# A hybrid decoder layer on Trainium2: the second weight sum of the two-unit pieces formed by an accumulating DMA

**Profiler page.** One profiled execution on the slowest core, in us unless ns is written; L12 is line 12 of the kernel. 1 busy time (PEld: TensorE's weight loads), 2 busy tenths in 40 slices (PEclk: granted clock), 3 DMA queues, 4 the chain that ended last, 5 costly groups with the idle time before them and its releaser, 6 DMA issues.

```text
span 1641.8 us, 20823 instructions
## 1 busy us (share of the span) xinstructions
PE 1592.5 (97%) x7858; PEld 1316.3 (80%) x7858; DVE 1092.7 (67%) x1320; ACT 790.1 (48%) x1048; POOL 158.3 (10%) x154
## 2 busy tenths in 40 slices
PE   6999999999999999999999999999999999999997
PEld 5888888887887887887887887888888778777885
DVE  5745745645646646556568758867677999888863
ACT  5434534435434444335335346556465845447442
POOL 4101001001001000010011011011010000001011
PEclk9999999999999999999999999999999999999999
DMA  8304314223223233133143337576566556775653
GB/s 261 78 26 115 84 38 129 57 76 90 77 57 99 73 77 96 51 89 83 51 113 101 137 136 210 192 192 220 140 189 187 196 196 209 202 217 112 196 116 52
DMA packets 192379, 206.19 MB, mean 126 GB/s; under 512 B 7491, under 2 KB 139846, under 8 KB 190726
## 3 DMA queue, kind: packets, MB, share of 16 engines
q1 hardware_dynamic: 176470, 161.69, 33.2%
q0 software_dynamic: 15856, 43.80, 11.2%
HBM read 180.28 MB, written 29.38 MB: 128 GB/s over the span
## 4 chain that ended last, share of the span: by engine, by line
PE 81%; issue 6%; DVE 5%; DMA 5%; ACT 2%; POOL 1%; SPq 0%; ACTq 0%; POOLq 0%; DVEq 0%
PE bank L740 14%; PE bank L744 14%; PE bank L742 14%; PE bank L1161 8%; PE bank L1163 8%; PE bank L1165 8%; PE bank L769 6%; DMA e_block<-branch_a 2%; PE bank L774 1%; DVE ring_lo L2117 1%; PE bank L930 1%; PE bank L946 1%; DMA operands<-branch_a 1%; ACT ring_hi L1520 1%; PE bank L940 1%
## 5 line engine op out<-in xcount | busy, mean ns | idle before, releaser
L740 PE MATMUL bank<-h_hi_r,w_hi 128*128 128x512 f32 x1008 | 421.5, 418 | 0.0
L744 PE MATMUL bank<-h_hi_r,w_raw_r 128*128 128x512 f32 x1008 | 396.9, 394 | 0.0
L742 PE MATMUL bank<-h_lo_r,w_hi 128*128 128x512 f32 x1008 | 394.1, 391 | 0.0
L2117 DVE TENSOR_TENSOR ring_lo<-operands,ring_hi 128x1024 fp32r<-128x1024 f32 x224 | 271.8, 1221 | 117.8 <-ACT ring_hi L1520 116.8
L1520 ACT ACTIVATE ring_hi<-operands 128x1024 fp32r<-128x1024 f32 x224 | 235.5, 1059 | 230.0 <-PE bank L1165 174.4
L744 PEld LDWEIGHTS bank<-h_hi_r,w_raw_r 128*128 128x128 f32 x1008 | 189.1, 188 | 43.0
L742 PEld LDWEIGHTS bank<-h_lo_r,w_hi 128*128 128x128 f32 x1008 | 190.3, 189 | 35.6 <-issue 1.7
L740 PEld LDWEIGHTS bank<-h_hi_r,w_hi 128*128 128x128 f32 x1008 | 189.9, 188 | 35.8 <-issue 1.7
L1161 PE MATMUL bank<-ring_hi,h_hi_r 128*128 128x512 f32 x480 | 190.6, 397 | 3.1 <-issue 3.1
L1163 PE MATMUL bank<-ring_lo,h_hi_r 128*128 128x512 f32 x480 | 189.4, 395 | 0.0
L1674 DVE TENSOR_TENSOR w_raw_r<-w_raw,w_hi 128x2048 fp32r<-128x2048 f32 x64 | 146.7, 2292 | 45.9 <-ACT w_hi L1219 44.7
(11 more groups left out here) (324 smaller groups left out, 2179.4 us busy)
## 6 DMA issues: line engine op xcount, KB each, us to landing
w_raw<-in_w_in_dram SPq DMA_DIRECT2D x64, 1024.0 KB, 6.0
operands<-in_w_in_dram SPq DMA_DIRECT2D x64, 512.0 KB, 4.7
operands<-in_w_o_dram SPq DMA_DIRECT2D x32, 512.0 KB, 4.9
operands<-in_w_in_dram POOLq DMA_DIRECT2D x16, 512.0 KB, 8.7
gates<-e_block POOLq DMA_DIRECT2D x16, 512.0 KB, 5.3
operands<-in_w_out_gdn_dram SPq DMA_DIRECT2D x16, 512.0 KB, 4.0
operands<-gates SPq DMA_DIRECT2D x16, 512.0 KB, 5.2
operands<-in_w_out_moba_dram SPq DMA_DIRECT2D x16, 512.0 KB, 4.6
```

What stands on the lines that cost most here:

```text
L740: pe.matmul(PJ[slot % 2][:], w_hi[slot % 2][:, c], h_hi[:, k, :], start=(k == 0), stop=False, skip_group_check=True)
L742: pe.matmul(PJ[slot % 2][:], w_hi[slot % 2][:, c], h_lo[:, k, :], start=False, stop=False, skip_group_check=True)
L744: mm = pe.matmul(PJ[slot % 2][:], w_lo[slot][:, c], h_hi[:, k, :], start=False, stop=(k == KT - 1), skip_group_check=True)
L2117: dve.tensor_tensor(ring_lo[:, n % RINGS, :], operand(q, p, j), ring_hi[:, n % RINGS, :].bitcast(F32), ALU.subtract).then_inc(s["op_lo"], 1)
```

**Starting point.**

- median of three runs: 1641.9 us
- the profiled execution: 1643.32 us, of which the span from the first to the last instruction is 1641.8 us
- TensorE busy: 1592.5 us, 97% of the span, 7858 matmuls
- VectorE busy: 1092.7 us, 67%
- ScalarE busy: 790.1 us, 48%
- POOL busy: 158.3 us, 10%
- chain that ended last: TensorE 81%, VectorE 5%, DMA 5%, ScalarE 2%
- accumulating DMAs of weights (line 691): 24 of 512 KB, all in four-unit pieces
- T2 by VectorE (line 2219): 8 additions, two in each two-unit piece

**Task.**

```python
h = rms_norm(x, norm_w)
proj = h @ w_in                       # q|k|v, z, beta, alpha of branch A; q|k|v, z of branch B; gates
oa = rms_norm(gated_delta_rule(...)) * silu(gdn_z)      # 8 heads of 128
ob = moba_attention(...) * silu(moba_z)                 # 8 heads of 128
y_gdn  = oa @ w_out_gdn               # 512 x 1024 by 1024 x 2048
y_moba = ob @ w_out_moba              # 512 x 1024 by 1024 x 2048
merged = sigmoid(g_gdn) * y_gdn + sigmoid(g_moba) * y_moba
x = x + merged @ w_o
```

**Patch.** In two-unit pieces T2 is now formed as in the others: POOL issues `add_22` for units 0 and 1 of every piece, `op_hi` at PS2 and `form_t4` wait for that DMA's semaphore `acc`, and `form_t2` is gone. The load of W22 by SP stays, since PS4 and T3 read it. The counts of sums formed (`t_base` and what follows it) are adapted.

```diff
 def t_base(q):
-    return sum((3 if ku(b) == 4 else 4) * ku(b) for b in range(q))
+    return sum(3 * ku(b) for b in range(q))
...
-def added(q):
-    return 16 * (sum(ku(b) == 4 for b in range(q)) + 1)
+def added(q, j):
+    return 16 * sum(j < ku(b) for b in range(q + 1))
...
                 if q == W0:
                     finish_block(q - 1, 3)
-                if ku(q) == 4:
-                    add_22(q, 0)
-                    add_22(q, 1)
+                add_22(q, 0)
+                add_22(q, 1)
                 if q > 0 and q != W0:
                     finish_block(q - 1, 3)
...
-                elif p == PS2 and ku(q) == 4:
-                    act.wait_ge(acc[j], added(q))
                 elif p == PS2:
-                    act.wait_ge(s["t_formed"], t2_formed(q, j))
+                    act.wait_ge(acc[j], added(q, j))
...
-            def form_t2(q, j):
-
-                dve.wait_ge(op_loaded[SLOT_A][2 + j], op_loads(q, 2 + j, SLOT_A))
-                dve.wait_ge(s["op_hi"], unit(q, PS1, j) + 1)
-                dve.wait_ge(s["t_formed"], t1_formed(q, j))
-                dve.tensor_tensor(ops[:, SLOT_A, j, :], ops[:, SLOT_A, j, :], ops[:, SLOT_A, 2 + j, :], ALU.add)\
-                    .then_inc(s["t_formed"], 1)
-
             def form_t4(q, j):
 
-                if ku(q) == 4:
-                    dve.wait_ge(acc[j], added(q))
-                else:
-                    dve.wait_ge(s["t_formed"], t2_formed(q, j))
+                dve.wait_ge(acc[j], added(q, j))
...
-                elif at < 4:
-                    form_t2(q, at - 2)
```

More of the change, by code:

```diff
@@ L81, in t_base, with t4_formed @@
 def t_base(q):
-    return sum((3 if ku(b) == 4 else 4) * ku(b) for b in range(q))
+    return sum(3 * ku(b) for b in range(q))
 def t1_formed(q, j):
     return t_base(q) + j + 1
-def t2_formed(q, j):
+def t4_formed(q, j):
     return t_base(q) + ku(q) + j + 1
-def t4_formed(q, j):
-    return t_base(q) + (1 if ku(q) == 4 else 2) * ku(q) + j + 1
 def t3_formed(q, j):
-    return t_base(q) + (2 if ku(q) == 4 else 3) * ku(q) + j + 1
-def added(q):
-    return 16 * (sum(ku(b) == 4 for b in range(q)) + 1)
+    return t_base(q) + 2 * ku(q) + j + 1
+def added(q, j):
+    return 16 * sum(j < ku(b) for b in range(q + 1))
 def op_loads(q, j, slot, nth=0):
```

**Predicted.** TensorE was taken to bound the whole kernel, but VectorE A1 and A2. 2.6 + 5.8 + 3.3 + 3.4 = 15.1 us on the profiled 1643.3 gave 1658.4, so 1657.0 us for the median; range 1647 to 1666.

**Effect.** The kernel now needs 1.4% more time.

The changed kernel takes 1664.5 us (median of four runs, 1662.3 to 1665.8) against 1641.9 us: a ratio of 1.0137 with a 95% interval of 1.0122 to 1.0151, so 22.6 us slower. The forecast was 1657.0 us in a range of 1647 to 1666. The profiled execution after took 1665.7 us, 22.4 more than that of before.

The account below looks back on a forecast made before the run.

Parts of the forecast that it names:

- A1, +2.6: First two-unit piece: second accumulate lands at 1304.9 against the rounding at 1302.32, delaying it 2.6 us (bounds +1.8, +5.2).
- A2 and B1, +5.8: Second and third two-unit pieces: +3.1 us each from late accumulates, less 0.4 us of TensorE's slack (bounds 2.4, 9.2).
- landing of 7.4 us: A2 and B1: time to landing taken for the second of two accumulates that came together.
- B2, +3.3: Last two-unit piece: a turned block's copy on ScalarE stands behind the late accumulate, delaying TensorE's turns 3.3 us.
- The clock, +3.4: TensorE's new waits in B1 and B2: two more drops of the granted clock, 1.7 us each (bounds 0, 5.1).
- chain through ScalarE's copy-out: At PS2: ScalarE rounds unit 1, then copies P11 out of PSUM; only then may TensorE start.
- landings like a plain store: Rival, second DMA of A1, A2 and B1: lands in 2.9 us, so not slower, 1641 us; chance 0.07.
- estimate of 3.2 us: Rule for a 512 KB DMA: 2.0 us plus bytes over 436 GB/s; about no change; forecast took the rows instead.
- Taken up by waits that exist: Rival: A1's, B2's and the clock's delays go into TensorE's existing waits, 5.8 us left, 1648 us; chance 0.10.
- Worse: Rival, all four pieces: second accumulates land in 10.0 us, A2 also pays a clock drop; 26.9 us, 1669; chance 0.07.
- 3.5 us for A1: The worse rival's extra in A1, for a second accumulate landing in 10.0 us.

Follow-up runs that it names:

- e7: Kernel before with the second sum by DMA in A1 alone, VectorE forming it in the other pieces; 1643.7 us, ratio 1.0018.
- e9: Changed kernel with POOL's stores and SP's second gate load in A2 and B1 held until both accumulates landed; 1656.9 us, ratio 1.0104.
- e8: Kernel before with the second sum by DMA in B2 alone, VectorE forming it in the other pieces; 1649.3 us, ratio 1.0051.
- e1: Changed kernel with the copy of P11 out of PSUM moved between the two roundings of PS2; 1660.2 us, ratio 1.0112.
- e2: Kernel before, VectorE still forming the sums, with the copy of P11 moved between the two roundings of PS2; 1641.9 us, ratio 1.0005.
- e11: Changed kernel with T3 formed earlier, where VectorE waits for the accumulates, the copy of P11 left in place; 1661.5 us, ratio 1.0121.
- e5: Changed kernel with the copy of P11 between PS2's roundings and T3 formed where VectorE waits for the accumulates; 1651.7 us, ratio 1.0058.
- e3: Changed kernel with plain DMAs in place of the eight accumulating ones, the addition of T1 left out; 1652.1 us, ratio 1.0075.
- e6: Changed kernel with POOL's stores in A2 and B1 issued only after both accumulates landed, SP's loads unchanged; 1662.9 us, ratio 1.0131.

**Why the prediction was right, and where its sum was off.**

It had the direction and the mechanism: the first rounding of PS2 waits 6.0 to 7.8 us for the DMA in A1, A2 and B1, TensorE waits before PS2, a turn in B2 waits for ScalarE, and the delay doesn't shrink from piece to piece. Term by term, against the 22.2 us of the stretch:

- **A1, +2.6.** The wait grew from 3.69 to 6.14, +2.45; the second accumulate landed in 6.3 us (6.5 taken). Right. (That e7 measures +2.4 in all is no second proof: there the wait, a longer stretch at the lower clock and the shorter wait at A2's start come together.)
- **A2 and B1, +5.8.** TensorE idles 4.03 + 5.82 there, less 0.92 that the wait at A2's start is shorter: +8.9. The term that was too small is the landing of 7.4 us for the second of two; the measured landings are 9.7 and 10.6. It came from a pair that had a store of POOL beside it but, unlike those in A2 and B1, no load of SP. That load's issue stands in the trace of before (second gate loads at 1347.9 and 1387.1) and was never placed beside the new DMA; the sum put what the extra transfers and SP's loads do to each other at nothing. e9 points at the load from the other side: without it the landings are 7.7 and 7.4, though single ones came as early with it.
- **B2, +3.3.** Idle time at the turns grew from 1.94 + 0.92 + 1.19 = 4.05 (the first is shown below, the others are in the earlier trace rows) to 2.96 + 3.76 = 6.72, +2.7. By idle time right, down to the turn that waits for ScalarE; in e8 the clock there costs about as much again.
- **The clock, +3.4.** Measured +8.25, the largest miss. The step counted drops: two more, each as dear as the one seen, 1.7 us. The stretch has six instead of two: those of A1 and of A2's start as before, and four new ones, in A2 (3.4 us), in B1 (6.7) and at the two waits of B2 (3.4 and 3.3); and the one of A1 lasts 6.7 us, twice that of before. A stretch at the lower clock that is full of work costs not quite half its length: 9 matmuls in 3.40 us against 16 at the full clock. (The 0.80 us that the prediction reads for a matmul in the slow part is the first one behind a wait, those that follow take 0.63; the sum doesn't use it.) A1's longer drop cost nothing in the end: counted from the stretch's start, PS2 in A1 and the start of A2 are both 2.4 us later, so the wait at A2's start, 0.92 us shorter, gave back what the drop lost.

The first turn of B2 in the kernel before, for the term B2 above:

```profile
1423.88 1.09 PE L1177 MATMUL bank<-ident,e_block 128*128 128x128 f32 x8 [1.94 <-DMA e_block<-branch_a]
```

The sum 2.45 + 8.9 + 2.7 + 8.25 is 22.3. The measured time lies inside the range because the range had room for it, near its upper end; two of the four terms were short, by 3.1 and 4.9 us, and that the time still fell inside is in part luck.

One reading behind the sum was wrong, and the sum did not show it: that TensorE is released at PS2 by a chain through ScalarE's copy-out. As a description of the rows it holds. As the cause by itself it doesn't (e1, e2): with the copy out of the way TensorE waits for low parts, since VectorE stood still; only with both orders changed does the copy's place count (e11, e5). The text had said so of A2, that VectorE carries the 3.1 us on; it was the better reading for all three pieces.

The rivals: landings like a plain store did not come (none of the eight under 5.9 us). The estimate of 3.2 us by the Trainium skill, DMA: Bandwidth & Descriptors, in the section on the anatomy of one DMA on the gpsimd path, is met by the lone store of the earlier trace rows and not even by the plain transfers of e3, 4.1 us and more, with other traffic under way. "Taken up by waits that exist" came to 0.92 us at A2's start, no more. "Worse" came in A2 and B1 (second landings of about 10 us, a drop of the clock in A2) and not in A1; the result lies between the forecast and it. Without its 3.5 us for A1 it would have stood at +23.4 in the sum, though with 5.1 us for the clock, and more for the waits than was measured.

**What to carry to other kernels.**

When a sum is moved from a busy engine to a DMA, ask what that engine does until the DMA lands; if its next instruction needs the sum, the time saved is spent waiting, and everything behind it waits along. Price the landing from a row with the same neighbours, loads of other queues included, as they run beside it in the new place. A wait's last name (here a copy-out) is not shown as its cause until moving it makes the lost time go away rather than change its name; and two causes in a row may each seem worth little until both are moved.

**What was not expected of the hardware.**

- A load of 512 KB from another queue is late beside an accumulate of 512 KB. SP's second gate loads of A2 and B1 land in 4.1 us each in the kernel before, where no accumulate is near; beside the second accumulates they take 6.9 and 8.0 in the kernel after, 6.8 and 6.0 in e6 (5.9 and 6.3 beside the plain transfers of e3), and behind them in e9 3.8 and 4.2. The accumulate seems to be late by it too: 9.6 and 9.0 in e6, 7.7 and 7.4 in e9, with the spread told above.
- The clock made 8.25 of the 22.2 us, with waits that add up to 14. In e5 the stretch has 22.9 us of idle time, in many small waits, and 179.8 of busy time; in the change without reordering 30.2 and 184.0. That the clock suffers less where idle time is cut small is read from these runs and was not tried by itself, and the same wait of 3.7 us came with 3.4 us at the lower clock in the kernel before and 6.7 in e8.
- An accumulating DMA takes longer to issue on POOL: 1.22 and 1.21 us in A1 after, 0.72 and 0.74 for the plain ones in the same place in e3.
